# Eight-core hybrid decoder step: constant ones on TensorE in the opening, state copies and pooling sums at other jobs, one gain table replicated

## The chip, the cores and the metric

The program runs on the 8 cores of one Trainium2 chip (cores 0 to 3 are one die, 4 to 7 the other). Each core runs the same instructions on its own data, and no core waits for another. The metric is the device time of the slowest core in microseconds. In the text PE is TensorE, DVE is VectorE, ACT is ScalarE, POOL is GpSimd, and SP is SyncE, which issues most of the transfers.

## What is computed

One layer of a decoder trunk, for a prompt of 2048 tokens and for 8 single new tokens, D = 1024. All is float32.

```python
shift, scale, gate = split(silu(c) @ w_ada + b_ada, 3)            # "modulation"
h = rms_norm(x, norm_g) * (1 + scale) + shift
q, k, v, z_a, u_b, z_b, g_a, g_b = split(h @ w_in)
# branch A: 3 groups x 4 heads, (window, dilation) = (128,1), (512,4), (2048,16);
#   q and k are RMS-normed per head; group outputs are combined by their softmax denominators
# branch B: trailing means of u_b over 2, 4, 8 and 16 positions, minus the token, times w_pool
m = sigmoid(g_a) * ((a * silu(z_a)) @ w_a_out) + sigmoid(g_b) * ((p * silu(z_b)) @ w_b_out)
y = x + gate * (m @ w_out)
# further outputs: the last rows of K and V (prompt); for each new token its K/V buffers of
#   128, 512 and 2048 rows moved up by one row with the new row at the end; the pooling state
```

## The kernel before

**Split of the work.** A core takes half of the sequence and one of four residue classes of it. For group 0 it needs keys and values of 1152 consecutive tokens (9 tiles of 128), for the rest only its own class. Every product with a weight is done in three passes: weight and activation are each split into a high part (float32r) and a low part (the rest), and PE computes high x high, low x high and high x low (lines 1271 to 1273), 8 k-tiles each, so 24 matmuls of 256 columns per job.

**Jobs and units.** `plan()` makes a list of 128 jobs. A unit is one load of weights (1 MB for K and V, 512 KB for others); ACT makes its high part `wH` (line 679), DVE its low part `wL` (line 915). Units lie in six slots. Jobs 0 to 35 are K and V of group 0 (K half 0, K half 1 and V half 0 go piece by piece, three tiles each: jobs 0 to 8 are piece 0, 9 to 17 piece 1, 18 to 26 piece 2; jobs 27 to 35 are V half 1 with unit 3). Jobs 36 to 41 are K and 42 to 47 V of group 1 (units 4 to 7), 48 to 55 K and 56 to 63 V of group 2 (units 8 to 11), 64 to 67 are the pooling inputs U, 68 to 79 Q, then the gates, Y parts and Y. Unit 3 is loaded once job 20 is done, unit 4 after job 23, unit 5 after 26, unit 6 after 35. ACT and DVE split a unit three jobs after its load was issued, at job 23 for unit 3 (`SPLIT_LAG`). Of each unit of K and V from group 1 on, PE also makes a small product with the last 16 tokens straight from `w_raw` (line 1319), at the job where it is split, ahead of that job's own product.

**Order on each engine.** Each engine walks through the jobs in its own program, and the order in it is fixed by hand with job numbers. The products write PSUM banks 0, 1 and 2 in turn: job n waits until the bank of job n - 3 has been read (for a K job that is done by DVE's `key_norm`, line 963, which writes `kst`; for a V job by ACT). On DVE the split of a unit stands at the head of its job, ahead of the key rows of the job before:

```python
for u in splits_at.get(n, ()):
    if UNITS[u]["kind"] in "KVU":
        weights_lo(u)
if n - 1 in KJ:
    key_norm(n - 1)
```

**The opening.** SP issues, in this order: c, piece 0 of x, four blocks of modulation weights (`ada_in`, 1 MB each, four buffers), constants, unit 0, four more blocks (each waits for a buffer, line 409), `gains` (the k gains, one row of 1.5 KB broadcast to 128 partitions, line 430), unit 1, pieces 1 and 2 of x with unit 2 between, and piece 3 (`cls_raw`, line 412). PE multiplies each block as it lands (line 1289), four column groups side by side. Four blocks give shift and scale of k-tiles 0 to 3, the next four those of 4 to 7; DVE and ACT then make the high and low parts of h. The first products run between the blocks: `product(0, ...)` and half of `product(1, ...)` before the last transposition of the modulation rows.

**RMS norm by piece.** ACT squares a piece (`x_square`, line 651, at jobs 1, 9 and 18), DVE adds its k-tiles (lines 847 to 849, `xsq`), PE sums over partitions by a matmul with ones (`x_sum`, line 1281, after the jobs `SUM_AT`), ACT and DVE make the inverse root one job later (`ROOT_AT`), and the parts of h follow, two k-tiles per job (`PARTS_AT`).

**Gate weights.** The third part of the modulation is loaded in eight blocks of 512 KB into three buffers (`GATE_LOAD`, line 442) and multiplied at `GATE_RUN` (line 1304).

**State copies.** The K/V buffers of the new token are moved by DMA from HBM to HBM, in 31 copies (24 for group 2, 6 for group 1, one for group 0; line 470). SP issues them one by one between jobs, each once the job before is done:

```python
COPY_FROM, COPY_TO = 5, V0_LAST + 7          # V0_LAST is job 35
while copies < len(pieces) and n >= COPY_FROM and copies * (COPY_TO - COPY_FROM) <= (n - COPY_FROM) * len(pieces):
    sp.wait_ge(proj_done, n)
    copy_piece(copies)
    copies += 1
```

Weight loads of the same job stand ahead of this loop in SP's program, behind the copies of all earlier jobs.

**Pooling sums.** The means over 2, 4, 8 and 16 positions are taken on h itself (the projection is linear). POOL makes the window sums of k-tiles 0 to 2 (from line 605), DVE those of tiles 3 to 7 (lines 996 to 1014, at the jobs `MEAN_AT`); ACT makes the high part two jobs later, DVE the low part three jobs later (line 1020). Jobs 64 to 67 need all of them.

Of the kernel before, what the change touches and what calls it, by code (L numbers as in the profile page):

```python
# [28 lines left out]
P = 128  # L29
# [121 lines left out]
def build(nc, t):  # L151
    whole = ExitStack()
    with whole:
# [168 lines left out]
        MEAN_AT = [V0_LAST + 1 + i for i in (0, 1, 1, 4, 8, 12, 16, 20)]  # L322
# [9 lines left out]
        SUM_AT = (3, 11, 20)  # L332
        ROOT_AT = tuple(n + 1 for n in SUM_AT)
        PARTS_AT = {at + 1 + i: (p + 1, (2 * i, 2 * i + 1)) for p, at in enumerate(ROOT_AT) for i in range(KT // 2)}
        GATE_LOAD = {3: range(GATE_BUFS), 8: range(GATE_BUFS, 2 * GATE_BUFS), 11: range(2 * GATE_BUFS, KT)}
        GATE_RUN = {7: range(GATE_BUFS), 10: range(GATE_BUFS, 2 * GATE_BUFS), 13: range(2 * GATE_BUFS, KT)}
# [61 lines left out]
        with nc.Block() as block:  # L398
            @block.sync
            def _(sp):  # L400
                def load(n):

                    u = UNITS[n]
                    sp.dma_start(slot_of(w_raw, n), t["ws"][u["chunk"]:u["chunk"] + u["chunks"]].rearrange("a p x -> p a x")).then_inc(w_landed[u["slot"]], 16)
# [25 lines left out]
                sp.dma_start(gains[:, :, :].rearrange("p g e -> p (g e)"), t["k_gain"].to_broadcast([P, GROUPS * E])).then_inc(gains_in, 16)  # L430
                sp.dma_start(gain_rows[:, :], t["gain_rows"]).then_inc(gains_in, 16)
                load(1)
# [39 lines left out]
                COPY_FROM, COPY_TO = 5, V0_LAST + 7  # L472
# [151 lines left out]
            def _(act):  # L624
# [51 lines left out]
                def weights_hi(n):  # L676
                    u = UNITS[n]
                    act.wait_ge(w_landed[u["slot"]], landed_count[n])
                    nc.scalar.activation(slot_of(wH, n), slot_of(w_raw, n), ACT.Copy).then_inc(w_hi, 1)  # L679
# [5 lines left out]
                x_root(0)  # L685
                weights_hi(0)
                first_highs(0)
# [146 lines left out]
            def _(dve):  # L834
# [338 lines left out]
                weights_lo(0)  # L1173
                first_parts(0)
                first_normed(1)
                modulation_rows(1)
# [87 lines left out]
            def _(pe):  # L1264
# [242 lines left out]

                pe.wait_ge(made_const, 2)
                pe.wait_ge(sc_ready, 1)
                for i in range(ADA_BUFS):  # L1510
                    if i == 2:
                        x_sum(0)
                    ada(i)
# [3 lines left out]
                ada(ADA_BUFS)  # L1517
                ada(ADA_BUFS + 1)
                product(0, range(KH))
                ada(ADA_BUFS + 2)  # L1520
                ada(ADA_BUFS + 3)
                product(1, range(KH // 2))
                modulation_T(1)
                product(1, range(KH // 2, KH))
# [54 lines left out]
    "vec": (P, 40 + GROUPS), "k_gain": (1, GROUPS * E), "gain_rows": (NROWS // 2, 2 * E), "ada": (2 * KT // ADA_ROWS, P, ADA_ROWS, D), "gada": (KT, P, D),  # L1579
# [40 lines left out]
def arrange(x_prompt, x_sample, state_kv_w128, state_kv_w512, state_kv_w2048, state_pool, c_prompt, c_sample, norm_g, w_ada, b_ada, w_in, q_gain, k_gain,  # L1620
# [24 lines left out]
    for core in range(CORES):  # L1645
        half, c = divmod(core, CLASSES)
        t0 = half * SPAN
        ctx = np.zeros((CTX, D), np.float32)
        first = t0 + c - P
        ctx[max(-first, 0):TOKENS] = x[max(first, 0):first + TOKENS]  # L1650
        ctx[SAMPLE] = xs[core]
        hist = x[c:SPAN:CLASSES] if half else np.zeros((HISTORY, D), np.float32)
        mine = np.concatenate([x[t0 + c:t0 + SPAN:CLASSES], np.repeat(xs[core:core + 1], CW - OWN, 0)])
        const, mask = constants(half, c)
        cores.append(dict(
            xc=up(ctx), xh=up(hist), xo=up(mine), cT=up(np.concatenate([c_prompt, c_sample[core:core + 1]])),
            const=const, mask=mask, vec=vec, k_gain=k_gain[0].reshape(1, -1), gain_rows=gain_rows, ada=ada, gada=gada, ws=ws, wpool=wpool,
            pstate=state_pool[0, core], state0=state_kv_w128[0, core].reshape(128, 2, HE), state1=state_kv_w512[0, core].reshape(512, 2, HE),
            state2=state_kv_w2048[0, core].reshape(2048, 2, HE)))
# [35 lines left out]
```

## Time and profile before

| what | value |
|---|---|
| time, median of 3 runs | 503.45 us (503.05 to 505.0) |
| time of the profiled execution | 506.93 us |
| its span (first to last instruction), core 3, the slowest | 505.1 us |
| spans of cores 0 to 7 | 494.5, 501.5, 499.5, 505.1, 497.5, 504.5, 499.1, 504.5 us |
| mean granted TensorE clock by core | 0.968 to 0.975 |
| busy on core 3: PE, DVE, ACT, POOL | 90%, 59%, 44%, 7% |
| HBM read, written (core 3) | 78.58 MB, 16.87 MB |

How to read it: all times in the views are microseconds from the start of the span of the core named. The profiled execution is one execution; 1.8 us of its 506.93 lie around the span of core 3, and it stands 3.5 us above the median of the three runs. A granted clock of 1.00 is 2.4 GHz, of 0.50 is 1.2 GHz. A group with "<-" says what was written from what. In stretches, the DMA share is the mean busy share of the core's 16 DMA engines, and GB/s counts each byte moved once, for a copy from HBM to HBM too.

### The profile page before, as it was taken

The numbers are of one execution on the slowest core, as the hardware profiler recorded it, in microseconds if no ns is written. First come the engines' busy times: TensorE is split into PE (matmuls) and PEld (weight loads), VectorE is DVE, ScalarE is ACT, GpSimd is POOL, SyncE is SP. The second block draws the span as 40 slices with busy tenths as digits, with TensorE's granted clock in tenths as the row PEclk, the third lists the DMA queues.
The fourth block names the chain that finished last, engine by engine and source line by source line (L and its number), as shares of the span: only waits on it lengthen the run. The fifth ranks groups of instructions, "written<-read, shape, count | busy, mean of one in ns | idle before, by whom it ended". The sixth has DMA issues, their size and how long they took to land.

```text
span 505.1 us, 9344 instructions; the slowest of 8 cores (494.5 to 505.1 us)
## 1 busy us (share of the span) xinstructions
PE 454.2 (90%) x3817; PEld 414.7 (82%) x3817; DVE 297.4 (59%) x558; ACT 221.4 (44%) x447; POOL 35.9 (7%) x69
## 2 busy tenths in 40 slices
PE   0647699997988989898989999999999999999997
PEld 0226699997877977787888999999888888899997
DVE  0564793847731179479982155555566466768942
ACT  3133664543542147234543263446664444564430
POOL 0000000063079100000000000000000000000000
PEclk9959899998999999799999999999999999999999
DMA  7999949525765267031454466685542352247541
GB/s 223 323 339 262 324 138 219 163 83 140 159 162 133 84 204 252 17 129 71 143 173 145 150 187 242 203 283 165 170 125 85 126 167 105 85 127 249 192 143 42
DMA packets 28794, 85.03 MB, mean 168 GB/s; under 512 B 3328, under 2 KB 13368, under 8 KB 26976
## 3 DMA queue, kind: packets, MB, share of 16 engines
q1 hardware_dynamic: 23568, 79.72, 51.8%
q10 hardware_dynamic: 5184, 4.72, 2.7%
q8 instruction: 30, 0.49, 0.4%
q14 instruction: 12, 0.10, 0.1%
HBM read 78.58 MB, written 16.87 MB: 189 GB/s over the span
## 4 chain that ended last, share of the span: by engine, by line
PE 68%; DMA 15%; DVE 9%; ACT 4%; issue 2%; SPq 1%; ACTq 0%; DVEq 0%
PE ps L1271 19%; PE ps L1273 18%; PE ps L1272 17%; DMA ada_in<-in_ada 7%; DMA w_raw<-in_ws 7%; PE ps L1476 3%; DVE wL L915 2%; PE ps L1458 1%; PE ps L1319 1%; PE ps L1438 1%; DVE xsq L847 1%; ACT wH L679 1%; DVE means_raw L1014 1%; DMA out_kv<-kst 1%; ACT xsq L651 1%
## 5 line engine op out<-in xcount | busy, mean ns | idle before, releaser
L915 DVE TENSOR_TENSOR wL<-w_raw,wH 128x1024 fp32r<-128x1024 f32 (+1 forms) x68 | 95.8, 1413 | 59.4 <-ACT wH L679 59.2
L679 ACT ACTIVATE wH<-w_raw 128x1024 fp32r<-128x1024 f32 (+1 forms) x68 | 81.5, 1203 | 20.3 <-DMA w_raw<-in_ws 20.2
L1271 PE MATMUL ps<-wH,hH 128*128 128x256 f32 x288 | 85.8, 298 | 2.4 <-DVE kst L963 1.3
L1271 PE MATMUL ps<-clsH,wH 128*128 128x258 f32 x288 | 84.9, 295 | 0.0
L1272 PE MATMUL ps<-wH,hL 128*128 128x256 f32 x288 | 83.1, 289 | 0.0
L1273 PE MATMUL ps<-wL,hH 128*128 128x256 f32 x288 | 82.9, 288 | 0.0
L1273 PE MATMUL ps<-clsL,wH 128*128 128x258 f32 x288 | 81.7, 284 | 0.0
L1272 PE MATMUL ps<-clsH,wL 128*128 128x258 f32 x288 | 81.5, 283 | 0.0
L1271 PE MATMUL ps<-wH,clsH 128*128 128x256 f32 x224 | 66.0, 295 | 5.0 <-DVE kst L963 5.0
L1272 PE MATMUL ps<-wH,clsL 128*128 128x256 f32 x224 | 63.9, 285 | 0.0
L1273 PE MATMUL ps<-wL,clsH 128*128 128x256 f32 x224 | 63.7, 284 | 0.0
L1271 PEld LDWEIGHTS ps<-wH,hH 128*128 128x128 f32 x288 | 56.3, 196 | 7.0 <-issue 6.7
L1272 PEld LDWEIGHTS ps<-wH,hL 128*128 128x128 f32 x288 | 56.3, 196 | 0.3
L1273 PEld LDWEIGHTS ps<-wL,hH 128*128 128x128 f32 x288 | 56.3, 196 | 0.0
L1271 PEld LDWEIGHTS ps<-clsH,wH 128*128 128x128 f32 x288 | 54.4, 189 | 1.9 <-issue 1.8
L1272 PEld LDWEIGHTS ps<-clsH,wL 128*128 128x128 f32 x288 | 54.5, 189 | 0.1
L1273 PEld LDWEIGHTS ps<-clsL,wH 128*128 128x128 f32 x288 | 54.6, 189 | 0.0
L1271 PEld LDWEIGHTS ps<-wH,clsH 128*128 128x128 f32 x224 | 43.2, 193 | 9.7 <-issue 6.3
L1273 PEld LDWEIGHTS ps<-wL,clsH 128*128 128x128 f32 x224 | 43.4, 194 | 0.0
L1272 PEld LDWEIGHTS ps<-wH,clsL 128*128 128x128 f32 x224 | 43.2, 193 | 0.0
L1289 PE MATMUL ps<-ada_in,scT 128*32 128x256 f32 x128 | 13.2, 552 | 24.0 <-DMA ada_in<-in_ada 24.0
L716 ACT ACTIVATE sq<-ps 128x128 f32<-128x128 f32 x64 | 17.0, 271 | 38.7 <-PE ps L1273 38.6
(222 smaller groups left out, 799.3 us busy)
## 6 DMA issues: line engine op xcount, KB each, us to landing
w_raw<-in_ws SPq DMA_DIRECT2D x56, 512.0 KB, 4.1
w_raw<-in_ws SPq DMA_DIRECT2D x12, 1024.0 KB, 6.7
ada_in<-in_ada SPq DMA_DIRECT2D x8, 1024.0 KB, 14.6
out_skv<-in_state SPq DMA_DIRECT2D x22, 340.0 KB, 5.9
x_raw<-in_xc SPq DMA_DIRECT2D x3, 1536.0 KB, 20.2
V<-in_gada SPq DMA_DIRECT2D x8, 512.0 KB, 7.2
out_kv<-kst ACTq DMA_DIRECT2D x22, 128.0 KB, 2.1
out_skv<-in_state SPq DMA_DIRECT2D x8, 344.0 KB, 6.7
```

The lines of the kernel that those rows point to most:

```text
L651: nc.scalar.activation(xsq[:, :, 0:AT[p][1]], x_piece(p), ACT.Square).then_inc(xsq_ready, 1)
L679: nc.scalar.activation(slot_of(wH, n), slot_of(w_raw, n), ACT.Copy).then_inc(w_hi, 1)
L716: nc.scalar.activation(sq[:, i % 2, cols], bank(n % 3)[:, cols], ACT.Square, accum_out=kss[:, i % 3, hl:hl + 1]).then_inc(k_sq, 1)
L847: chained(nc.vector.tensor_tensor(xsq[:, 0:4, 0:n], xsq[:, 0:4, 0:n], xsq[:, 4:8, 0:n], ALU.add))
L915: nc.vector.tensor_tensor(slot_of(wL, n), slot_of(w_raw, n), f32(slot_of(wH, n)), ALU.subtract).then_inc(w_lo, 1)
L1014: done = nc.vector.scalar_tensor_tensor(means_raw[:, k, w * CW:w * CW + OWN], sums[w][:, 3:WIN], 1.0 / POOLS[w], at[:, 3:WIN, 3], ALU.mult ...
L1271: nc.tensor.matmul(out, sH, mvH, start=(i == 0), stop=False)
L1272: nc.tensor.matmul(out, sL, mvH, start=False, stop=False)
L1273: last = nc.tensor.matmul(out, sH, mvL, start=False, stop=(i == len(terms) - 1))
L1289: last = nc.tensor.matmul(bank(3 + half)[QUAD * j:QUAD * (j + 1), 0:2 * P], scT[:, k, :], ada_in[:, i % ADA_BUFS, k - k0, j * 2 * P:(j + 1 ...
L1319: last = nc.tensor.matmul(out, ts[:, k, :], weights(w_raw, n, k), start=(k < 4), stop=(k >= 4))
L1476: nc.tensor.matmul(out, PT[:, a, :], v, start=(a == 0), stop=False)
```

## The change

It makes these edits: (1) PE runs 65 matmuls of constant ones (128 x 128 times 128 columns, float32, into bank 6, which nobody reads): 24 before the first block of modulation weights, 5 between later blocks, 16 after the first transposition. `x_sum(0)` moves one block earlier, and all products of jobs 0 to 2 now stand behind the last block. (2) `k_gain` comes from the host as 128 equal rows, and its load stands behind that of unit 1. (3) In the opening ACT and DVE split unit 0 later. (4) `SUM_AT` goes from (3, 11, 20) to (4, 11, 22), and with it `ROOT_AT` and `PARTS_AT`. (5) `GATE_LOAD` and `GATE_RUN` move by one job. (6) `MEAN_AT` goes from jobs 36, 37, 37, 40, 44, 48, 52, 56 to 36, 37, 37, 43, 46, 52, 56, 59. (7) The 31 state copies are issued at jobs 4 to 20 instead of 5 to 42: one each at jobs 4, 5 and 20, two at each job between.

```diff
--- before.py
+++ after.py
@@ -319,7 +319,7 @@
         last_of = lambda kind: jobs_of(kind)[-1]
 
         V0_LAST = max(j["n"] for j in JOBS if j["kind"] == "V" and j["g"] == 0)
-        MEAN_AT = [V0_LAST + 1 + i for i in (0, 1, 1, 4, 8, 12, 16, 20)]
+        MEAN_AT = [V0_LAST + 1 + i for i in (0, 1, 1, 7, 10, 16, 20, 23)]
         PRE_ORDER = tuple(range(PRE))
         POOL_WINDOWS = PRE_ORDER
         POOL_LOWS = ()
@@ -329,11 +329,11 @@
         PIECE_AT = [min(j["n"] for j in JOBS if j["kind"] == "K" and j["g"] == 0 and j["tile"] == p * PTILES) for p in range(PIECES)]
         THIRD_AT = 2
         SQUARE_AT = (1, 9, 18)
-        SUM_AT = (3, 11, 20)
+        SUM_AT = (4, 11, 22)
         ROOT_AT = tuple(n + 1 for n in SUM_AT)
         PARTS_AT = {at + 1 + i: (p + 1, (2 * i, 2 * i + 1)) for p, at in enumerate(ROOT_AT) for i in range(KT // 2)}
-        GATE_LOAD = {3: range(GATE_BUFS), 8: range(GATE_BUFS, 2 * GATE_BUFS), 11: range(2 * GATE_BUFS, KT)}
-        GATE_RUN = {7: range(GATE_BUFS), 10: range(GATE_BUFS, 2 * GATE_BUFS), 13: range(2 * GATE_BUFS, KT)}
+        GATE_LOAD = {3: range(GATE_BUFS), 7: range(GATE_BUFS, 2 * GATE_BUFS), 11: range(2 * GATE_BUFS, KT)}
+        GATE_RUN = {6: range(GATE_BUFS), 10: range(GATE_BUFS, 2 * GATE_BUFS), 14: range(2 * GATE_BUFS, KT)}
         GATE_BIAS = 16
         GATE_OVER = min(n for n in jobs_of("V") if JOBS[n]["tile"] == TILES0 - 6)
 
@@ -427,9 +427,9 @@
                 load(0)
                 for k in range(ADA_BUFS, 2 * ADA_BUFS):
                     load_ada(k)
-                sp.dma_start(gains[:, :, :].rearrange("p g e -> p (g e)"), t["k_gain"].to_broadcast([P, GROUPS * E])).then_inc(gains_in, 16)
+                load(1)
+                sp.dma_start(gains[:, :, :].rearrange("p g e -> p (g e)"), t["k_gain"]).then_inc(gains_in, 16)
                 sp.dma_start(gain_rows[:, :], t["gain_rows"]).then_inc(gains_in, 16)
-                load(1)
                 load_x(1)
                 load(2)
                 load_x(2)
@@ -469,7 +469,7 @@
                     g, a, b = pieces[i]
                     sp.dma_start(t[f"skv{g}"][a:b], t[f"state{g}"][a + 1:b + 1]).then_inc(copied, 16)
 
-                COPY_FROM, COPY_TO = 5, V0_LAST + 7
+                COPY_FROM, COPY_TO = 4, 20
                 copies = 0
                 for n in range(len(JOBS)):
                     for u in [u for u in range(len(UNITS)) if UNITS[u]["after"] == n]:
@@ -683,8 +683,8 @@
                 nc.scalar.activation(scT[:, :, 0:2], c_in[:, :, :], ACT.Silu).then_inc(sc_ready, 1)
                 x_square(0)
                 x_root(0)
+                first_highs(0)
                 weights_hi(0)
-                first_highs(0)
                 first_highs(1)
                 weights_hi(1)
                 for n in range(len(JOBS)):
@@ -1170,9 +1170,9 @@
                 modulation_rows(0)
                 first_normed(0)
                 modulation(0)
-                weights_lo(0)
                 first_parts(0)
                 first_normed(1)
+                weights_lo(0)
                 modulation_rows(1)
                 modulation(1)
                 first_parts(1)
@@ -1505,23 +1505,32 @@
                         last = nc.tensor.matmul(bank(3)[:, h:h + 1], kc[:, h * E:(h + 1) * E], ones[:, 0:1], start=True, stop=True)
                     last.then_inc(as_done, 1)
 
+                def keep_busy(n):
+
+                    for _ in range(n):
+                        nc.tensor.matmul(bank(6)[:, 0:P], ones[:, :], ones[:, :], start=True, stop=True)
+
                 pe.wait_ge(made_const, 2)
                 pe.wait_ge(sc_ready, 1)
+                keep_busy(24)
                 for i in range(ADA_BUFS):
-                    if i == 2:
+                    if i > 1:
+                        keep_busy(5)
+                    if i == 1:
                         x_sum(0)
                     ada(i)
                 pe.wait_ge(const_in, 16)
                 modulation_T(0)
 
-                ada(ADA_BUFS)
-                ada(ADA_BUFS + 1)
-                product(0, range(KH))
-                ada(ADA_BUFS + 2)
-                ada(ADA_BUFS + 3)
-                product(1, range(KH // 2))
+                keep_busy(16)
+                for i in range(ADA_BUFS, 2 * ADA_BUFS):
+                    ada(i)
+                    if i < 2 * ADA_BUFS - 1:
+                        keep_busy(5)
+                product(0, range(KH // 2))
                 modulation_T(1)
-                product(1, range(KH // 2, KH))
+                product(0, range(KH // 2, KH))
+                product(1, range(KH))
                 product(2, range(KH))
                 for k in range(KH, KT):
                     for n in range(PTILES):
@@ -1576,7 +1585,7 @@
 
 INPUTS = {
     "xc": (P, KT, CTX), "xh": (P, KT, HISTORY), "xo": (P, KT, CW), "cT": (P, KT, 2), "const": (P, NCONST), "mask": (P, 2, KEYS),
-    "vec": (P, 40 + GROUPS), "k_gain": (1, GROUPS * E), "gain_rows": (NROWS // 2, 2 * E), "ada": (2 * KT // ADA_ROWS, P, ADA_ROWS, D), "gada": (KT, P, D),
+    "vec": (P, 40 + GROUPS), "k_gain": (P, GROUPS * E), "gain_rows": (NROWS // 2, 2 * E), "ada": (2 * KT // ADA_ROWS, P, ADA_ROWS, D), "gada": (KT, P, D),
     "ws": (NCH, P, CHUNK), "wpool": (P, 4, P), "pstate": (NPS, HE),
     "state0": (128, 2, HE), "state1": (512, 2, HE), "state2": (2048, 2, HE),
 }
@@ -1654,7 +1663,7 @@
         const, mask = constants(half, c)
         cores.append(dict(
             xc=up(ctx), xh=up(hist), xo=up(mine), cT=up(np.concatenate([c_prompt, c_sample[core:core + 1]])),
-            const=const, mask=mask, vec=vec, k_gain=k_gain[0].reshape(1, -1), gain_rows=gain_rows, ada=ada, gada=gada, ws=ws, wpool=wpool,
+            const=const, mask=mask, vec=vec, k_gain=np.repeat(k_gain[0].reshape(1, -1), P, 0), gain_rows=gain_rows, ada=ada, gada=gada, ws=ws, wpool=wpool,
             pstate=state_pool[0, core], state0=state_kv_w128[0, core].reshape(128, 2, HE), state1=state_kv_w512[0, core].reshape(512, 2, HE),
             state2=state_kv_w2048[0, core].reshape(2048, 2, HE)))
     return [{f"in_{k}": np.ascontiguousarray(a, dtype=np.float32) for k, a in core.items()} for core in cores]
```

## Rows read from the trace of the kernel before

**Rows 1.** The profile page, part 1: busy time, share of the span, instructions (core 3).

```profile
PE 454.2 (90%) x3817; PEld 414.7 (82%) x3817; DVE 297.4 (59%) x558; ACT 221.4 (44%) x447; POOL 35.9 (7%) x69
```

**Rows 2.** Waits of PE, core 3: waiter <- releaser: us in total, times, longest.

```profile
PE ps L1289 <- DMA ada_in<-in_ada: 24.0, 6, 14.1
PE ps L1271 <- DVE kst L963: 6.3, 3, 3.1
PE ps L1281 <- DVE xsq L849: 5.8, 2, 3.1
PE ps L1319 <- DMA w_raw<-in_ws: 5.6, 3, 3.1
```

**Rows 3.** Timeline of PE, core 3: start, us, instruction, [idle before <- releaser].

```profile
58.57 0.91 PE L1281 MATMUL ps<-xsq,ones 128*128 128x384 f32 x2 [2.66 <-DVE xsq L849]
...
204.09 0.55 PE L1271 MATMUL ps<-wH,clsH 128*128 128x256 f32 x1 [3.14 <-DVE kst L963]
```

**Rows 4.** Stretches, core 3: length, busy of five engines, clock, DMA share, GB/s.

```profile
121.00:125.00 4.00, 4.00 (x23) 4.00 (x22) 2.27 (x4) 0.47 (x1) 0.00 (x0) 0.57 1.07 222
203.00:206.50 3.50, 2.42 (x11) 2.45 (x12) 2.73 (x8) 0.00 (x0) 0.00 (x0) 0.51 0.00 0
```

**Rows 5.** The chain that ended last, core 3: start, us, what.

```profile
24.00 17.42 DMA ada_in<-in_ada
```

**Rows 6.** Stretches of the opening, core 3 (columns as in rows 4).

```profile
38.00:40.00 2.00, 1.85 (x19) 0.69 (x17) 0.00 (x0) 0.00 (x0) 0.00 (x0) 0.68 1.09 99
40.00:42.00 2.00, 0.54 (x12) 0.37 (x16) 0.00 (x0) 0.00 (x0) 0.00 (x0) 1.00 0.82 188
45.00:60.00 15.00, 10.01 (x76) 9.15 (x76) 12.12 (x19) 12.30 (x29) 0.00 (x0) 0.99 1.00 332
```

**Rows 7.** Timeline of SP's DMA issues, core 3.

```profile
24.37 0.64 SPq L430 DMA_DIRECT2D gains<-in_k_gain  x1
...
43.60 6.77 SPq L412 DMA_DIRECT2D cls_raw<-in_xh  x1
...
117.19 0.39 SPq L404 DMA_DIRECT2D w_raw<-in_ws  x1
```

**Rows 8.** Timeline of PE, core 3: seven matmuls of 128 columns.

```profile
365.21 1.83 PE L1476 MATMUL ps<-V,PT 128*128 128x128 f32 x14
```

**Rows 9.** Timeline of DVE and PE, core 3: key rows of job 2, start of job 5.

```profile
60.83 0.61 DVE L963 SCALAR_TENSOR_TENSOR kst<-ps,krs,gains 128x128 f32<-128x128 f32 x2
...
63.83 0.36 PE L1271 MATMUL ps<-wH,hH 128*128 128x256 f32 x1
```

**Rows 10.** Stretches with copies: three of core 3, then two of core 5.

```profile
105.00:110.00 5.00, 5.00 (x45) 5.00 (x44) 1.00 (x4) 1.48 (x6) 3.95 (x11) 1.00 0.25 70
80.00:85.00 5.00, 5.00 (x56) 4.11 (x54) 1.33 (x4) 4.13 (x11) 0.00 (x0) 1.00 1.12 221
85.00:90.00 5.00, 5.00 (x42) 4.74 (x39) 4.26 (x10) 1.65 (x7) 0.00 (x0) 1.00 0.80 153
80.00:85.00 5.00, 5.00 (x55) 4.11 (x54) 1.58 (x4) 4.38 (x11) 0.00 (x0) 1.00 1.02 285
85.00:90.00 5.00, 5.00 (x40) 4.74 (x39) 4.26 (x10) 1.39 (x6) 0.00 (x0) 1.00 0.64 181
```

**Rows 11.** The page, part 6: issue of x piece 3, KB, us to landing.

```profile
cls_raw<-in_xh SPq DMA_DIRECT2D x1, 1024.0 KB, 19.4
```

**Rows 12.** Timeline of ACT and PE, core 3: high part of unit 3, start of job 25.

```profile
129.74 1.90 ACT L679 ACTIVATE wH<-w_raw 128x2048 fp32r<-128x2048 f32 x1
...
134.83 0.35 PE L1271 MATMUL ps<-wH,hH 128*128 128x256 f32 x1
```

**Rows 13.** Core 6: its span, start of job 25, waits of PE in 100 to 300.

```profile
core 6: 499.1 us, clock 0.971
...
133.31 0.36 PE L1271 MATMUL ps<-wH,hH 128*128 128x256 f32 x1
...
PE ps L1271 <- DVE kst L963: 5.1, 2, 3.2
```

## The prediction, made before the change was run

> **What bounds the kernel now.** I read the page first: PE is busy 90% of the span [rows 1], so a gain has to come out of PE's waits or out of its clock. The waits of PE by releaser give the sizes: 24.0 us for the modulation weights, 6.3 for key rows (kst), 5.8 for sums of squares (xsq), 5.6 for weights (w_raw) [rows 2]. PE's timeline gives each its place: 2.66 us before the sum of piece 1; the 3.1 before job 43 [rows 3]; the rest of xsq, 3.1, is the sum of piece 3 behind job 20, the rest of kst lies before jobs 3 and 51, and w_raw is waited for at the small products of units 4, 5 and 6. The stretches show what such a wait costs later: in 121 to 125 and in 203 to 206.5 us, each time just behind one of them, the granted clock is 0.57 and 0.51, mostly the lower of the two levels (1.2 GHz) [rows 4]; the second goes on to 210, and another such stretch lies at 60 to 63. 4 us at 0.57 lose 1.7 us, 7 us at 0.51 lose 3.4.
>
> The opening is bound by DMA: the chain runs over the landing of the last modulation weights, 24.00 + 17.42 = 41.4 us [rows 5]. In 38 to 42 us the 16 DMA engines are busy but move 99 and 188 GB/s, where they move 332 in 45 to 60 [rows 6]. What follows those weights in SP's queue is `gains` (issued at 24.37) [rows 7], 192 KB read from one row of 1.5 KB. (233 + 144) x 2 / 332 = 2.3 us of transfers are lost.
>
> **The change part by part**, on core 3 unless another is named.
>
> *Ones on TensorE.* 24 + 10 + 16 + 15 = 65 matmuls of 128 columns. Seven such (14 records) took 1.83 us at the full clock [rows 8], 0.26 each; at half clock I take twice that. The first 24 are 6 to 12 us ahead of the first modulation weights at 14.1; the rest lie in the waits for later ones, a batch of 5 costing 1.3 to 2.6 us if such a wait is not there. In return, the products behind the last modulation weights find the full clock. They did so before too, except for the 12 that are now moved behind them. I take 0; bounds -1.5 and +3.4 us (36 products, each 0.095 dearer, if the clock is low there).
>
> *Gains replicated, and behind unit 1's load.* The read becomes 128 rows of their own. The last modulation weights, unit 1, x pieces 1 to 3 and all behind them land up to 2.3 us earlier; I take 2.2. The new order on ACT and DVE costs 0: unit 0's split is wanted only behind the last modulation weights, some 10 us later; without that cover it would be 1.9 + 2.3 us.
>
> *Sum of piece 1 after job 4.* Job 4 covers the 2.66 us. But job 5 needs the bank of job 2, and DVE normalises that one only behind the sums and unit 2's split, at 60.83 + 0.61 = 61.4 us [rows 9]. All of this starts from x piece 1, so it moves by the 2.2 to 59.3, where PE is ready at about 57.4. So 2.7 us of wait become 2.0, and with them the low stretch (1.7) probably goes. Job 5 began at 63.8 [rows 9]: it starts 4.4 us earlier in all.
>
> *Sum of piece 3 after job 22.* Its operand comes 3.1 us behind job 20, job 22 ends 6 us behind it: 3.1 us of wait and 1.7 of clock are gone. Its parts move two jobs later; GpSimd's windows start from them and have until job 36. Cost 0, bound +1.
>
> *Pooling sums at value jobs.* They leave DVE's queue ahead of key rows: the waits before jobs 43 and 51 go (3.1 + 1.9), and the low stretch from 203 (3.4). The last sum starts three jobs later, at 59, and its low part is wanted by job 64. Cost 0, bound +1.
>
> *Gate loads and products one job earlier or later* come with the copies below.
>
> *State copies in jobs 4 to 20.* These are 31 HBM-to-HBM copies, 30 of 340 KB. They leave jobs 21 to 41, where the weight loads had PE wait 5.6 us: gone. But now two are issued per job, in SP's queue and all ahead of the load of unit 3 (issued at the end of job 20, 117.2 before) [rows 7]. This term decides.
>
> What a copy takes of the DMA engines: alone, 0.25 x 5 = 1.25 us in 105 to 110 (70 GB/s: one copy). In 80 to 90 us, where all cores copy beside the gate loads, core 3's are busy 9.6 us for 1.87 MB; less 0.82 MB of loads at 332 GB/s, three copies took 7.1 us, 2.4 each. The same working on core 5 (8.3 us, 2.33 MB) gives 1.5 [rows 10]. After the change eight cores copy without a pause, so I take the mean of the crowded rows, **2.0**, with the bounds 1.25 and 2.4. The Trainium skill (HBM Reference, Specifications (TRN2)) gives each core of a pair about 358 GB/s; as a copy reads and writes, that would be 1.95 us a copy and, by the sum below, 499 us. The Trainium skill, same page and section, puts a core that streams alone at about 425 GB/s, 1.64 us a copy and 490 us; no run here shows one alone.
>
> The queue then: piece 3 of x landed at 43.6 + 19.4 = 63.0 [rows 7, 11], now 60.8. Behind it are eight gate loads and unit 3, 5.24 MB at 332 GB/s = 15.8 us, and 30 copies, 60.0 us: **unit 3 lands at 136.6**. Job 20 ends near 117: 117.2 less the 4.4 won, plus a new wait of 3.9 at the last gate products (60.8 + 12.6 of gate loads + 12 copies = 97.4, wanted at 93.5).
>
> Who waits: ACT stands at unit 3's high part and DVE at its low part, at job 23. Queued behind on ACT are the squares of job 23, on DVE the key row of job 22, whose bank PE's job 25 needs. Before, the high part began at 129.74 and job 25 at 134.83, with the low part between [rows 12]: 5.1 us. So job 25 now starts at 136.6 + 5.1 = 141.7, after some 12 us of wait and on the low clock (+1.7). All that was won ahead of it is lost, and 8.6 us more.
>
> *From job 25 on,* core 6 needs 499.1 - 133.3 = 365.8 us, less 5.1 of waits for kst and 1.7 of clock (one stretch as in rows 4) = 359.0 [rows 13]. Core 3 has 370.3 less 5.6, 5.0 and 3.4 = 356.3. The longer one sets the end.
>
> **Sum:** 136.6 + 5.1 + 1.7 + 359.0 = 502.4 us of span against 505.1. With the 1.8 us around it 504.2, against 506.93 of the profiled execution, which stands 3.5 above the median of 503.45. Forecast **500.7**. By the price c of a copy the time is 440.7 + 30c.
>
> **The rivals.**
>
> *Copies keep pace.* With c under some 1.45 us unit 3 lands by 121 to 124 and nothing waits. Then all gains stand: 4.4 and 4.5 to 4.8 ahead of job 25, 7 to 14 behind it. Spans come to 482 to 485, the time to 483. For it: core 5's 1.5, and the lone 1.25. Against: core 3's 2.4, and that in 45 to 60, with every core loading, core 3 gets no more than 332 GB/s with its DMA engines always busy [rows 6], although a load moves its bytes once through HBM and a copy twice. Chance 0.20. Between this and the forecast (c 1.45 to 1.75, 484 to 493) 0.12.
>
> *The queue is worse.* Reads and writes of eight cores hold each other up, and c is core 3's 2.4. Unit 3 lands at 148.6, job 25 starts at 153.7, the time is 512.7. From c = 2.1 on it is slower than before. For it: core 3's rows, taken in just such a crowd, though a short one; against: core 5's. Chance 0.23 (c over 2.15).
>
> *The ones or the gains don't do what they should.* If the clock stays low, the opening loses up to 3.4 us; if the gains read stays slow, all lands 2.2 later. In the forecast the first costs nothing, since unit 3's landing sets job 25 whatever PE did before, and the second gives 502.9; the fast case would become 486. Both are within the forecast's 0.45.
>
> **How the numbers follow.** The forecast's case (c 1.75 to 2.15, 493 to 505) has 0.45. The range takes in the fast case and everything up to c = 2.3: 483 to 510. About 0.5% (2.5 us) is what a measurement can tell from no change. Faster: the two fast cases, 0.32, and c 1.75 to 2.0, 0.20, together 0.52. Within it: c 2.0 to 2.18, 0.27. Slower: 0.21. As both signs hold much of the chance: the likeliest case alone has 493 to 505.
>
> **What would show it.** PE waits ahead of job 25, around 130 to 142 us, with ACT waiting for w_raw; the DMA share is near 1.0 from 65 to 135 us; copies land far later than 6 us after their issue; PE waits shortly at the gate products near 95. In the opening, 38 to 42 us moves 300 GB/s and more, and there is no wait of PE for xsq. Later there is no wait for w_raw at the small products, none of 3 us before job 43, and a full clock from 203 to 210. I am wrong if copies take about 1.2 us in the crowd: then unit 3 lands within 7 us of its issue, and the time is in the low 480s.

## The result and the profile after

The changed kernel took **515.26 us** (median of 4 runs, 514.08 to 517.42) beside 504.23 for the kernel before: ratio **1.021**, 95% interval 1.018 to 1.024. The forecast was 500.7, with a range up to 510. The profiled execution took 515.65 us, span 513.9.

First the places that the forecast had named, in the views of the changed kernel. A view of waits says who waited for whom: microseconds in total, how often, the longest. Waits of PE, core 3 (as in rows 2):

```profile
PE ps L1271 <- DVE kst L963: 17.8, 3, 14.6
PE ps L1289 <- DMA ada_in<-in_ada: 5.8, 5, 2.1
PE ps L1333 <- ACT rows L703: 4.5, 2, 3.4
PE ps L1304 <- DMA V<-in_gada: 4.2, 2, 2.5
PE ps L1281 <- DVE xsq L849: 1.4, 1, 1.4
PE ps L1319 <- DMA w_raw<-in_ws: 0.4, 1, 0.4
```

The 24.0 us for modulation weights of [rows 2] have become 5.8, since ones now fill them, and that is worth nothing as such. The waits for weights fell from 5.6 us to 0.4, those for sums of squares fell from 5.8 to 1.4. One new wait of 14.6 us outweighs it all. The chain of waits gives its cause: unit 3's load, issued at 121.92, took 22 us, where it took 6.5 before.

```profile
121.92 22.06 DMA w_raw<-in_ws
144.01 1.92 ACT wH L679
145.99 2.17 issue
148.62 0.35 DVE kst L963
149.11 0.55 PE ps L1271
```

From the landing to the start of job 25 it is 5.1 us, as in [rows 12]. Stretches of core 3 (columns as in rows 4):

```profile
38.00:40.00 2.00, 0.99 (x9) 0.80 (x8) 0.00 (x0) 0.00 (x0) 0.00 (x0) 1.00 0.95 313
40.00:42.00 2.00, 1.84 (x23) 1.26 (x24) 0.42 (x1) 0.00 (x0) 0.00 (x0) 1.00 0.96 311
...
60.00:100.00 40.00, 36.34 (x312) 33.57 (x312) 29.83 (x62) 19.40 (x61) 0.00 (x0) 0.95 0.99 211
100.00:144.00 44.00, 33.66 (x266) 32.56 (x266) 11.14 (x24) 11.18 (x40) 12.97 (x34) 0.85 0.98 178
105.00:130.00 25.00, 25.00 (x209) 24.95 (x208) 8.53 (x19) 10.65 (x38) 12.97 (x34) 0.98 1.00 165
144.00:150.00 6.00, 0.89 (x4) 0.92 (x5) 4.01 (x5) 2.99 (x7) 0.00 (x0) 0.50 0.38 127
150.00:154.00 4.00, 4.00 (x21) 4.00 (x21) 3.72 (x10) 1.88 (x6) 0.00 (x0) 0.51 0.11 35
```

From 60 to 144 us the DMA engines are full. In 105 to 130 nearly all they move is copies, and the 165 GB/s (a copy's bytes counted once) **give the price in such a crowd**: 0.348 MB / 165 GB/s = 2.1 us a copy. That is its bytes twice at the 332 GB/s of pure loads [rows 6]: 0.696 / 332 = 2.10.

The table has means over the eight cores of each profiled execution, in us; ratios are those of the timed runs, to the kernel before on the same chip. The rows from the third on are the experiments that follow; "old copies" is the changed kernel with its copies where they were (`COPY_TO` = 42, so that the last one goes out at job 41). In some executions two or more cores have a lower clock throughout (0.91 to 0.93); the ratios leave these out, but for copies alone (see there), and the four experiments that are missing in the table, all made on one chip, had no others, so that of them only what can be read on the other cores or in the opening is used:

```
                                jobs 0-2  job 5   job 20  job 25  span    ratio, 95% interval
                                end       start   end     start
before                          51.1      63.3    116.6   133.6   500.8   1
after                           50.8      61.1    120.6   148.1   509.7   1.021 (1.018-1.024)
copies alone                    51.2      63.1    128.5   152.2   521.6   1.040 (1.033-1.047)
half the bytes                  51.1      61.3    115.3   128.9   488.5   0.977 (0.970-0.985)
copies to job 29                51.9      62.2    116.0   129.8   495.3   0.988 (0.983-0.993)
old copies                      51.2      61.5    115.5   129.3   489.9   0.975 (0.967-0.983)
old copies, again               51.4      61.6    115.0   128.7   490.6   0.984 (0.977-0.990)
old copies, old sums            51.7      63.6    116.8   134.0   494.7   0.988 (0.984-0.991)
old copies, old pooling sums    51.7      61.9    116.1   129.7   495.3   0.994 (0.990-0.999)
copies 12 to 59                 51.9      62.2    115.6   129.1   491.6   0.987 (0.983-0.990)
```

### The profile page after: what moved, and what is told of

Read it like the earlier page. It is cut to its first block, busy times and chain, and to the rows that moved or that the text cites. A ratio compares the mean times of both kernels' runs of the same rounds, so it can differ in the third digit from the quotient of the medians.

```text
span 513.9 us, 9605 instructions; the slowest of 8 cores (506.3 to 513.9 us)
## 1 busy us (share of the span) xinstructions
PE 469.6 (91%) x3947; PEld 431.7 (84%) x3947; DVE 295.8 (58%) x558; ACT 221.5 (43%) x447; POOL 34.9 (7%) x69
## 2 busy tenths in 40 slices
DMA packets 28795, 85.04 MB, mean 166 GB/s; under 512 B 3328, under 2 KB 13368, under 8 KB 26976
## 4 chain that ended last, share of the span: by engine, by line
PE 74%; DMA 18%; ACT 3%; DVE 3%; issue 1%; ACTq 0%; DVEq 0%; SPq 0%
PE ps L1271 20%; PE ps L1273 19%; PE ps L1272 19%; DMA w_raw<-in_ws 9%; DMA V<-in_gada 4%; DMA ada_in<-in_ada 3%; PE ps L1476 3%; PE ps L1319 2%; DMA x_raw<-in_xc 2%; PE ps L1458 1%; DMA out_kv<-kst 1%; PE ps L1438 1%; ACT xsq L651 1%; PE ps L1384 1%; PE ps L1289 1%
## 5 line engine op out<-in xcount | busy, mean ns | idle before, releaser
L727 ACT ACTIVATE V<-ps 128x256 f32<-128x256 f32 x24 | 9.1, 381 | 41.9 <-PE ps L1273 41.9
```

The costliest lines, as they stand in the source:

```text
L727: nc.scalar.activation(dst, bank(n % 3)[:, 0:2 * E], ACT.Copy).then_inc(act_freed, 1)
```

## The experiments

**Undo the copies.** The theory was that the copies' place in front of unit 3's load is the whole loss; the rival, that other parts lose by themselves.

```
-                COPY_FROM, COPY_TO = 4, 20
+                COPY_FROM, COPY_TO = 5, V0_LAST + 7
```

> The changed kernel, with the state copies put back to jobs 5 to 41. Theory (all 30 copies stand ahead of the load of unit 3, each takes some 2.1 to 2.3 us of the DMA engines, and that load's lateness is what made the change slow): the wait of PE ahead of job 25 (14.6 us on core 3) is gone, unit 3 lands within 8 us of its issue, the low clock at 137 to 154 us is gone, and what the opening, the sums and the pooling sums won stands: span 486 to 491, ratio to the kernel before 0.965 to 0.975. Rival (the other parts, the gate products one job early above all, cost time by themselves): no faster than the kernel before, ratio 0.99 to 1.01.

Ratio 0.975. Unit 3 landed 8.3 us after its issue at 114.9 on core 3 (4.7 to 9.7 on the eight cores), no core waited over 1.0 us ahead of job 25, and the wait of 4.2 at the gate products is gone. The theory holds: 0.975 against 1.021 hang on one line. Waits for weights are back, 3.1 us on core 3.

**The copies alone**, in the kernel before.

```
-                COPY_FROM, COPY_TO = 5, V0_LAST + 7
+                COPY_FROM, COPY_TO = 4, 20
```

> The kernel before, with only the copies moved to jobs 4 to 20. Theory (queue ahead of unit 3): piece 3 of x lands at 63 as before, unit 3 84 us behind it as in the changed kernel, so at 147, and job 25 starts at 152; the weights' waits of 5.6 us are gone; span 517 to 520, ratio 1.025 to 1.03, so a little slower than the whole change. Rival (the copies only collide with the change's other parts, such as the earlier gate loads): ratio 1.00 to 1.01, no wait over 5 us ahead of job 25.

Worse than expected, 1.040, though landing and start came as foretold:

```profile
128.93 18.93 DMA w_raw<-in_ws
147.88 1.92 ACT wH L679
149.86 2.17 issue
152.23 0.62 DVE kst L963 x2
152.98 0.55 PE ps L1271
```

With nothing won ahead, job 20 itself ends 12 us later than before; on core 3 the gate products wait 7.5 us, and behind these waits the clock is 0.74 in 80 to 100 us (before: no such wait, and 1.00). From x piece 3 to unit 3 it is 82 to 85 us on the eight cores, close to the changed kernel (80.7 to 83.9): the queue's length hardly depends on the rest of the change. The rest from job 25 on didn't shrink with the weights' waits (369 us against 367). In part that is the clock, and with it a part of the 1.040: cores 6 and 7 had 0.92 in this profile, and the other six took 368 us, against 367 before. The one execution with 0.956 or more on all cores took 525.8 us, 1.034 of the kernel before. What is left isn't explained in full; the profile has row-select waits of 3.6 and one of 2.5 before L1396 on core 3.

**Bytes or number.** Each copy moves the first half of its rows; the second half isn't moved.

```
                    g, a, b = pieces[i]
+                   b = a + (b - a + 1) // 2
```

> The changed kernel, in which each of the 31 copies moves the first half of its rows only (the second half of each piece of the state isn't copied). Theory by bytes: a copy costs half, 1.1 us; unit 3's queue is done by about 115, before its issue at 122, so it lands within 6 us of its issue and PE doesn't wait ahead of job 25; ratio 0.955 to 0.97. Rival (a price per transfer, whatever its size): unit 3 still lands past 135 and the ratio stays over 1.0.

Unit 3 landed at 119 to 123 on all cores and PE didn't wait ahead of job 25. Copies, and the packets that they are cut into, are as many as before (28795 packets on both pages); only the bytes are fewer: a price by bytes. The DMA share on core 3 in 100 to 118 us fell to a third, with all 30 copies still ahead of unit 3:

```profile
60.00:100.00 40.00, 39.30 (x342) 36.51 (x343) 29.95 (x63) 19.11 (x60) 0.00 (x0) 0.96 0.82 196
100.00:118.00 18.00, 18.00 (x155) 18.00 (x154) 10.11 (x16) 8.44 (x27) 12.97 (x34) 1.00 0.29 81
```

The ratio of 0.977 is above the 0.955 to 0.97 expected: what the other parts bring had been put too high.

**Fewer ahead.** `COPY_FROM, COPY_TO = 4, 30`.

> The changed kernel with the copies spread over jobs 4 to 29: 18 instead of 30 stand ahead of unit 3's load. Theory: 60.1 + 16 + 18 x 2.26 = 117, so the queue is empty just ahead of the load's issue, it lands by 130 and PE waits at most 2 us ahead of job 25; the later copies lie before the loads of the small units and may have PE wait 1 to 5 us there; ratio 0.96 to 0.975. Rival (the crowd itself is slow, however long it lasts, as each core's copies wait for the others'): unit 3 past 135, ratio 0.99 or more.

Right on unit 3 (landed 119 to 127, job 25 waited 0 to 0.9 us), short on the ratio: the small units' loads now stand behind the other 13 copies, and PE waited for weights 4.1 to 6.6 us at 131 to 152, for instance on core 3:

```profile
PE ps L1319 <- DMA w_raw<-in_ws: 4.1, 2, 2.5
```

**Another queue.** Is it the order in SP's queue, or the engines' time? The same copies, after the same jobs, from GpSimd.

```
             @block.gpsimd
+                for n in range(4, 21):
+                    while copies < len(pieces) and copies * 16 <= (n - 4) * len(pieces):
+                        g, a, b = pieces[copies]
+                        pool.wait_ge(proj_done, n)
+                        pool.dma_start(t[f"skv{g}"][a:b], t[f"state{g}"][a + 1:b + 1]).then_inc(moved_on, 16)
+                        copies += 1
                 own_columns()
```

> The changed kernel with the same 31 copies after the same jobs, but issued by GpSimd on its own queue instead of SP's (GpSimd's own work, which begins near 108 us, starts some 12 us later). Theory (the order in SP's queue is what makes unit 3 late): unit 3's load passes the waiting copies, shares the DMA engines with them and lands 3 to 9 us after its issue at 118 to 122, so by 130; the wait of PE ahead of job 25 falls from 14.6 to 3 us or less; ratio 0.96 to 0.985. Rival (bandwidth: the engines have to finish what was issued before, whichever queue it is in): unit 3 lands at 138 or later, ratio above 1.01.

The rival won. Core 3's PE waits (this kernel is 11 lines longer: L1315 is the gate product, L1282 the first product), its unit 3, and the DMA queues (packets, MB, share of the 16 engines) on the page:

```profile
PE ps L1315 <- DMA V<-in_gada: 12.2, 2, 10.9
PE ps L1282 <- DVE kst L974: 8.8, 3, 5.6
```

```profile
133.09 13.04 DMA w_raw<-in_ws
```

```profile
q1 hardware_dynamic: 22576, 68.72, 42.4%
q0 software_dynamic: 992, 11.00, 10.2%
```

q1 is SP's queue, q0 that of GpSimd. The gate loads, which had been ahead of most copies, now share with them and are 10.9 us late; job 20 ended at 133, and unit 3's load was issued then. The same view for 133.1 to 137 us, and for 137 to 141 (a share over 100% comes from packets that end outside the window):

```profile
q0 software_dynamic: 53, 0.72, 113.0%
```

```profile
q1 hardware_dynamic: 77, 0.32, 50.6%
q0 software_dynamic: 19, 0.07, 8.9%
```

For 4 us the load moved nothing while copies filled the engines, by 141 it had moved at most 0.32 of its 1.05 MB, and it landed at 146.1, behind the last copy (141.6). So a queue of their own for the copies didn't let the load pass them, and it took from the gates the place ahead that the order had given them. The two cores with a clock as before (2 and 3) had spans of 516.6 and 513.9.

**Copies late.** `COPY_FROM, COPY_TO = 26, 90`, from the kernel with old copies.

> The changed kernel with the copies in jobs 26 to 89, one in some two jobs, in the stretch in which the DMA engines were nearly idle. Theory: nothing collides up to job 26, the gates land early and their products don't wait; a load behind one copy is late by at most 2 us, which its lead of a job or more hides; PE's waits for weights at 131 to 198 us (0 to 5.5 us by core with copies in jobs 5 to 41) fall under 2 us; 1 to 4 us faster than with copies in jobs 5 to 41: ratio 0.96 to 0.972. Rival (the loads of later units are tighter than the early ones, and stores of key rows and the copies hold each other up): new waits for weights past 200 us, ratio 0.975 or more.

Its time is not read. Core 3, at a clock of 0.992, had a span of 485.9, against 486.3 (0.979) in the run without ones, which has its copies in jobs 5 to 41. It had no wait for weights, as the theory has it, but 3.4 us at the row selects. Others did wait for weights, up to 3.9 us in all (core 0), and six cores waited 1.4 to 5.4 at L1396. It stays open which is better. The tamer form, `12, 60`, was run on another chip:

> The changed kernel with the copies in jobs 12 to 59, one in 1.5 jobs: none ahead of the gate loads, 6 ahead of unit 3, done before the stores of the key rows near 240 us. Theory: the waits for weights at 131 to 198 us stay under 1 us each, and it is 0 to 3 us faster than with copies in jobs 5 to 41. Rival (as fast as that, or slower, as loads in 130 to 240 us now meet copies that they didn't meet): w_raw waits of 3 us or more in all, ratio higher by 0.003 or more.

No gain: 0.987, and 491.6 us of span beside 490.6. Cores 3 and 5 still waited for weights 3.6 and 3.3 us in all, and the row selects took in what the other cores won: ACT waited for the store of a key row to land, 5.4 us on core 1, where the kernel with old copies on that chip has 2.4.

```profile
ACT kst L727 <- DMA out_kv<-kst: 5.4, 1, 5.4
```

```profile
ACT kst L727 <- DMA out_kv<-kst: 2.4, 1, 2.4
```

**Without the ones** (copies in jobs 5 to 41, `range(0)` in the helper).

> The changed kernel with the copies back in jobs 5 to 41 and without the matmuls of ones. Theory of the prediction (they cost nothing and give at most 1.5 us, as the last modulation weights at 40 to 41 set the start of the products): the products of jobs 0 to 2 start at the same time and end within 1.5 us of 50 us; ratio 0.97 to 0.98. Rival (the clock is low in the opening without them, and 144 products lose): the granted clock in 42 to 50 us is under 0.8, jobs 0 to 2 end 3 us or more later, ratio over 0.98.

The opening can be read. Core 3 (0.979 over the whole run) without ones, then with (the first run with old copies):

```profile
24.00:40.00 16.00, 6.97 (x62) 2.37 (x62) 10.05 (x16) 4.30 (x5) 0.00 (x0) 0.55 1.00 342
40.00:50.00 10.00, 10.00 (x81) 8.98 (x73) 6.27 (x14) 4.32 (x5) 0.00 (x0) 0.86 0.99 327
```

```profile
24.00:40.00 16.00, 11.29 (x124) 8.23 (x122) 10.06 (x16) 4.31 (x5) 0.00 (x0) 1.00 0.98 334
40.00:50.00 10.00, 9.85 (x93) 9.07 (x90) 5.66 (x14) 4.32 (x5) 0.00 (x0) 1.00 1.00 325
```

The granted clock in 24 to 40 us is 0.55 without and 1.00 with them. Yet jobs 0 to 2 end at 52.0 on the mean of the cores, instead of 51.2 in the first run with old copies and 50.9 to 51.0 in the three others of this chip, which have the ones; on core 3 they end at 51.0 instead of 51.5. Counted from the last modulation weights they end 11.8 us later, against 10.0 to 10.6 in the runs with ones. So in the new order of products the ones bring 0.8 to 1.8 us. But the kernel before, without ones and with its first products between the blocks, needs 10.1: beside it, ones and new order together bring nothing. The times of this kernel, all with cores at the lower clock, are 1.010 (1.007 to 1.013) of the kernel before.

**Gains broadcast again**, ahead of unit 1's load, copies in jobs 5 to 41.

> The changed kernel with the copies back in jobs 5 to 41, and the gains read again from one row for all partitions, ahead of unit 1's load. Theory: the 16 DMA engines move 99 to 190 GB/s for 4 us again; the last modulation weights, unit 1 and the pieces of x land 1.3 to 3 us later, and the wait of PE before job 5 (2.0) grows to 4 to 5; job 5 starts at 62.5 to 64 instead of 60.4 to 61; ratio 0.004 to 0.006 above that of the same kernel with replicated gains. Rival (the landing moves but is hidden): job 5 at 61 or earlier.

The landings are those of the theory, but they are hidden, as the rival has it (job 5 a little later than its 61). Unit 1 landed at 47.1 instead of 44.4 and x piece 1 at 51.8 instead of 50.2 (means), but the last modulation weights did not come later (40.8, 41.2), and job 5 started at 61.3 and 61.5.

**Old sums, old pooling sums**, each alone, beside the kernel with old copies on one chip.

```
-        SUM_AT = (4, 11, 22)
+        SUM_AT = (3, 11, 20)
```

> The changed kernel with the copies in jobs 5 to 41, as before and on another chip, as the base for the three runs beside it and to see whether it beats both kernels. Theory: ratio 0.965 to 0.98, no wait of PE over 2.5 us after job 5 on a core with a full clock. Rival (the gain of the first measurement was that chip's): 0.99 or more.

> The same with the sums of squares back after jobs 3, 11 and 20. Theory of the prediction: piece 3's sum waits 3.1 us again behind job 20 with a clock near 0.57 for 4 us behind it (4.8 together), so job 25 starts 4.5 to 5 us later than in the kernel beside it; piece 1's sum waits 1 to 2 us before job 4, in place of the 2.0 before job 5. Rival (the operand of piece 3's sum is earlier now, as x is): under 1.5 us of wait behind job 20, job 25 at most 1.5 us later.

The sum of piece 3 waits again:

```profile
119.82 1.22 PE L1281 MATMUL ps<-xsq,ones 128*128 128x256 f32 x2 [3.17 <-DVE xsq L849]
```

Job 5 starts 2.0 us later, job 20 ends 1.8 later, job 25 starts 5.3 later. So the first sum is worth 2.0, the third 3.5 (4.8 given); of the difference at job 25, 4.1 are left in the span of the profiled executions (3.8 in the mean of the timed ones, below).

```
-        MEAN_AT = [V0_LAST + 1 + i for i in (0, 1, 1, 7, 10, 16, 20, 23)]
+        MEAN_AT = [V0_LAST + 1 + i for i in (0, 1, 1, 4, 8, 12, 16, 20)]
```

> The same with the pooling sums at their old jobs (4, 8, 12, 16, 20 jobs behind the first three). Theory of the prediction: waits of 3.1 and 1.9 us before jobs 43 and 51 and a clock near 0.51 for 7 us (3.4) come back, the wait and the span are 7 to 8.5 us over those of the kernel beside it (the same core, full clock). Rival (part of these waits hung on the weights' lateness before): 1 to 4 us.

Both waits came back on all cores (2.7 to 3.2, and 1.9), but the span grew by 4.7 (5.7 in the mean of the timed executions), not 7 to 8.5. On core 3 the clock explains it. Its low stretch behind the wait is there, in the kernel with the old pooling sums:

```profile
195.00:205.00 10.00, 8.35 (x54) 7.44 (x55) 3.29 (x8) 2.18 (x5) 0.00 (x0) 0.66 0.05 20
```

and the kernel beside it, without that wait, has low stretches at other places, where this one has 1.00:

```profile
145.00:155.00 10.00, 8.11 (x59) 6.76 (x59) 2.29 (x1) 2.96 (x4) 9.53 (x10) 0.83 0.50 159
295.00:305.00 10.00, 10.00 (x72) 9.85 (x71) 4.09 (x11) 2.95 (x5) 0.00 (x0) 0.83 0.42 143
```

10 x 0.34 = 3.4 us lost there, 10 x 0.17 x 2 = 3.4 here, and over the whole run the clocks are 0.982 and 0.983. The first of the two follows a wait for weights of 1.9 us; PE was busy all through the second. Why the clock fell there is open.

The kernel with the copies in jobs 5 to 41 beats the kernel before on two chips (0.975, 0.984) and, through it, the changed one (1.021) by 4 to 5%. It wasn't run on the third chip. Its nearest relatives there, without the ones and with the gains broadcast, took 511.1 and 509.5 us (medians) beside 506.3 for the kernel before, with four cores or more at a clock under 0.94 in every run, where the kernel before had none. So the gain is shown for two chips, not for all.

## Why the prediction was wrong

The mechanism was right: all copies ahead of unit 3's load, ACT and DVE behind it, job 25 late by the 5.1 us of [rows 12], won time lost there. The failed step is the sum of the queue, **"5.24 MB at 332 GB/s = 15.8 us, and 30 copies, 60.0 us: unit 3 lands at 136.6"**, and two steps by its side. The 14.6 us between forecast and median:

1. *Queue up to unit 3:* 136.6 forecast, 144.0 measured, **7.4**. x piece 3 landed at 60.1 (60.8 forecast); from there it took 83.9 us where 75.8 were given (80.7 to 83.9 on the eight cores). By the time that the packets of core 3's trace took on the 16 engines, these 83.9 us are:

```
                                              given   core 3   mean of 8
30 copies                                      60.0     60.2     59.3
gate loads and unit 3                          15.8     19.2     18.3
the 31st copy, up to unit 3's landing             0      1.8      1.8
stores of key rows and the rest                   0      1.2      1.3
engines idle                                      0      1.5      1.1
```

   So the 2.0 us for a copy came out on average, with 2.1 where copies had the engines for themselves and less beside loads. What the sum had too low are the loads: beside copies, 5.0 MB of them took 19.2 us, 260 GB/s and not the 332 of pure loads. How the profile divides the time between a load and a copy that move side by side can't be checked here; with each at its price alone, 2.1 and 332 GB/s, the two terms are 63 and 15.8, and 5 us are left for the other three lines.

   The 31st copy (0.52 MB) was left out because it is issued behind unit 3's load. But all of its 16 packets had started before that load had landed, on every core: the 16 engines don't finish a transfer together, and those that are done go on to the next. Counted all together, the 31 copies twice and the loads once, it is 27.2 MB, and at 332 GB/s 82.0 us; the mean of the cores is 81.8.

   The bound of bytes twice at 332 GB/s stood in the text as an argument against the fast case and wasn't worked out as a price. Put into the prediction's formula as one price c for everything, the measured time is (83.9 - 15.8) / 30 = 2.27, and gives 508.8. The Trainium skill (HBM Reference, Specifications (TRN2)) puts a core of a pair at about 358 GB/s, from which the prediction's estimate of 1.95 came; in 105 to 130 us eight cores reading and writing got 330 each, and the measurement decides.
2. *From job 25 on:* 360.7 forecast, 364.8 on core 3, which set the end, **4.1**. On core 6, from which the step was worked out, it was 359.3. Core 3 was given 356.3 + 1.7. It waited 3.4 us at the row selects (1.6 before), behind ACT's wait of 3.7 for a key row's store, and then had a clock of 0.72 in 262 to 274 us, where it had 1.00 before. The forecast took a core's old waits away and gave it no new ones. Why that store is late on some cores is open; PE's wait behind it was 3.1 to 3.3 on four cores in the run with half the bytes as well, where the copies were long done.
3. *The profiled execution against the median:* taken as 3.5 as before, measured 0.4, **3.1**. That offset was one execution's chance, and it doesn't carry over.

The rival "the queue is worse" (0.23), with its point c = 2.1 for slower, is the one that came, by its length and its sign. Its reason is not borne out: where only copies ran, reads and writes together got as much as pure loads. Its price, 2.4, was too high, and that its time, 512.7, came out near is luck, by steps 2 and 3.

Of the parts:
- *Ones:* 0 forecast (-1.5 to +3.4) for ones and new order together, and 0 measured, as above; on mean the last modulation weights landed at 40.9 and 40.8, and jobs 0 to 2 ended at 51.1 and 50.8.
- *Gains:* "The last modulation weights, unit 1, x pieces 1 to 3 and all behind them land up to 2.3 us earlier; I take 2.2": wrong for the first, about right for unit 1, whose load also changed places with it (2.7), 1.1 to 1.6 for x. On PE it brought nothing.
- *Sum of piece 1:* job 5 was to start 4.4 us earlier; it was 3.4 on core 3 and 2.3 on the mean of the cores, of which the run with old sums shows 2.0 for this sum. The step that failed is "All of this starts from x piece 1". ACT's square of that piece, in the changed kernel and then before:

```profile
51.17 2.75 ACT L651 ACTIVATE xsq<-x_raw 128x3072 f32<-128x3072 f32 x1
```

```profile
52.38 2.76 ACT L651 ACTIVATE xsq<-x_raw 128x3072 f32<-128x3072 f32 x1
```

  The piece had landed at 48.3 and 51.2. The square started 1.0 us behind the end of jobs 0 to 2 both times: ACT's own order held it, so the earlier landing moved nothing by itself. The 2.0 us ahead of job 5 came on all cores, as forecast; the low clock behind them stayed on some (0.72 in 60 to 66 on core 3).
- *Sum of piece 3:* wait gone, 3.5 instead of 4.8. *Pooling sums:* waits gone, 4.7 to 5.7 instead of 8.4, as above.
- *Gate products:* 3.9 forecast, 4.2 measured; that they take the clock down behind them (job 20 ended at 121.9, not 117) was missed, and cost nothing, since unit 3 was later still.
- *Weights' waits:* 5.6 forecast, 5.2 gone on core 3.

With the copies undone the parts add up. The span, as a mean over cores and over those timed executions of the last chip that count here, is 500.2 us for the kernel before (9 executions), 491.1 with old copies (3), 494.9 with the old sums too (4) and 496.8 with the old pooling sums (7). So the sums bring 3.8 and the pooling sums 5.7, together 9.5 of 9.1 us, and nothing is left for ones and gains. On the chip of the first four experiments it is 11.1 in all. The forecast's fast case, 483, had put twice that, with 5.6 of it for weights that only earlier copies give.

## What to carry to other kernels

A transfer waits for the bytes queued ahead of it, and in the one run that tried it a second queue didn't get around them. Before bulk work is moved into a stretch, sum all bytes up to the next load that someone waits for: loads once, HBM-to-HBM copies twice, stores, and what is issued shortly behind the load, at the rate that the trace shows for full engines. Read each engine's order before crediting an earlier landing: what a busy engine will only come to later gains nothing. And a removed wait is worth its own length; the low clock behind it came back elsewhere in the one case looked at here, so don't book it as well.

## What the runs showed of the hardware

- With eight cores copying, a copy costs its bytes twice at the rate of pure loads: 330 GB/s of reads and writes per core, beside 332 of loads alone. With hardly anything else under way (105 to 110 us before, rows 10) it costs 1.25 us of their time instead of 2.1.
- Beside copies loads are slower too: 5.0 MB took 19.2 us of the engines' time, 260 GB/s, by the packets of the trace.
- The 16 engines don't finish a transfer together: all packets of a copy issued behind unit 3's load had started before that load had landed, on all eight cores.
- A load issued on the hardware queue while copies of the software queue were under way moved nothing for 4 us and landed 4.5 us behind the last of them, 13 us after its issue, on core 3 of the one run that had it.
- Reading one row for all partitions slows only what comes behind it: the loads ahead of it landed at the same time (40.8 and 41.2 us), unit 1 behind it 2.7 us later.
- The granted clock can be lower with PE busy throughout (0.83 in 295 to 305 us), with no wait just ahead.
